# Four waits of TensorE reordered, and the fifth expert's loads released by quarters

**Profiler page.** How to read it: one execution, slowest core, us unless ns; L and a number is a source line. 1 busy time by engine, 2 the same in 40 slices (tenths; PEclk the granted TensorE clock), 3 DMA queues, 4 the chain that set the end, 5 groups by cost and what they waited for, 6 DMA issues and landing times. The chain is left out here.

```text
span 1082.6 us, 19305 instructions
## 1 busy us (share of the span) xinstructions
PE 956.9 (88%) x8138; PEld 636.5 (59%) x8138; DVE 489.6 (45%) x1235; ACT 237.7 (22%) x483; POOL 4.7 (0%) x11
## 2 busy tenths in 40 slices
PE   9999999999999999999999998867776667776686
PEld 7987567764489999644676545534433334443343
DVE  4792956543385556556237655322212222112222
ACT  2016213451121111001212033221121222121222
POOL 0100000000000000000000000000000000000000
PEclk9999999999999999999999999998888888888888
DMA  9644320035344444753204889999999999999996
GB/s 361 269 181 159 143 92 2 2 150 209 128 154 158 156 156 166 297 197 126 108 1 180 334 304 417 422 427 432 427 427 428 428 430 427 427 430 429 427 428 259
DMA packets 26396, 289.61 MB, mean 268 GB/s; under 512 B 3015, under 2 KB 4648, under 8 KB 8424
## 3 DMA queue, kind: packets, MB, share of 16 engines
q1 hardware_dynamic: 26344, 288.86, 65.4%
HBM read 287.80 MB, written 1.05 MB: 267 GB/s over the span
## 5 line engine op out<-in xcount | busy, mean ns | idle before, releaser
L421 PE MATMUL ps<-sb_ring,sb_own 128*32 128x256 f32 x1936 | 159.1, 490 | 101.8 <-DMA sb_ring<-w_exp 99.2
L421 PEld LDWEIGHTS ps<-sb_ring,sb_own 128*32 128x32 f32 x1936 | 82.9, 139 | 175.6 <-issue 102.7
L2573 DVE TENSOR_TENSOR sb_own<-sb_own,ps 128x128 f32<-128x128 f32 x32 | 9.2, 287 | 314.9 <-ACT sb_own L1753 314.9
L1173 PE MATMUL ps<-sb_nsa,sb_ring 128*128 128x128 f32 x640 | 74.7, 275 | 0.0
L1173 PEld LDWEIGHTS ps<-sb_nsa,sb_ring 128*128 128x128 f32 x640 | 73.1, 192 | 0.0
L441 PE MATMUL ps<-sb_ring,sb_own 128*32 128x256 f32 (+1 forms) x1024 | 60.3, 375 | 3.5 <-DVE sb_own L2573 2.7
L1764 ACT ACTIVATE sb_own<-ps 128x256 f32<-128x256 f32 x32 | 12.3, 385 | 211.6 <-PE ps L421 211.6
L1173 PE MATMUL ps<-sb_hT,sb_ring 128*128 128x128 f32 x480 | 56.9, 275 | 0.0
L1173 PEld LDWEIGHTS ps<-sb_hT,sb_ring 128*128 128x128 f32 x480 | 55.3, 192 | 0.1
L747 PE MATMUL ps<-sb_ring,sb_hT 128*128 128x512 f32 (+1 forms) x128 | 49.9, 546 | 0.0
L441 PEld LDWEIGHTS ps<-sb_ring,sb_own 128*32 128x32 f32 x1024 | 30.7, 109 | 29.4 <-issue 11.2
(11 more groups left out here) (548 smaller groups left out, 1484.9 us busy)
## 6 DMA issues: line engine op xcount, KB each, us to landing
sb_ring<-w_exp SPq DMA_DIRECT2D x90, 2048.0 KB, 22.1
sb_ring<-w_in SPq DMA_DIRECT2D x13, 2048.0 KB, 8.2
sb_ring<-w_gu SPq DMA_DIRECT2D x11, 2048.0 KB, 7.9
sb_ring<-w_dn SPq DMA_DIRECT2D x10, 1024.0 KB, 6.4
sb_ring<-w_out SPq DMA_DIRECT2D x4, 2048.0 KB, 10.1
sb_ring<-w_branch SPq DMA_DIRECT2D x2, 2048.0 KB, 8.2
sb_ring<-w_in SPq DMA_DIRECT2D x2, 1024.0 KB, 9.3
sb_ring<-cmp_w SPq DMA_DIRECT2D x1, 2048.0 KB, 7.9
```

Source lines behind the costliest of these rows:

```text
L421: m = pe.matmul(ps[group(j), 2, 0:256], hgT[:, k, :], w[j // 2][k][:, (j % 2) * 256:(j % 2 + 1) * 256], start=(k == 0), stop=(k == KT - 1))
L1173: m = pe.matmul(out[:, i, :], w[:, k, i * P:(i + 1) * P], h[:, k, :], start=start and i == 0 and k == 0, stop=(k == KT // 2 - 1), skip_gro ...
```

**Timings so far.**

| what | value |
| --- | --- |
| median of three runs | 1083.79 us |
| the profiled execution's own time | 1084.42 us |
| its span | 1082.6 us |
| TensorE matmul busy | 956.9 us (88%) |
| VectorE, ScalarE busy | 489.6 us, 237.7 us |
| DMA | 289.61 MB, mean 268 GB/s |

**Reference program.**

```python
# layer 1
h = rms_norm(x, mix_norm_gain)
proj = jnp.einsum('bsd,de->bse', h, w_in)          # qkv, gates, attention inputs
...
u = lax.linalg.triangular_solve(ia, v * beta[..., None], left_side=True, lower=True, unit_diagonal=True)
...
hid = jax.nn.silu(jnp.einsum('bnlgd,ldh->bgnh', blocks, w1))   # compress_blocks
# layer 2, mixer
z = x1 * v
z = bidirectional_long_conv(z, h_fwd, h_bwd) + z * f_bias.astype(jnp.float32)
...
y = head_rmsnorm(jnp.concatenate([y_hyena, y_fourier], axis=-1), mix_g).astype(x.dtype)
return x + y @ w_out
# layer 2, experts: each token goes to its group's two best of 32
def expert_block(args):
    e, rows_tok, rows_w = args
    xb = tok[rows_tok]
    a = xb @ w_gate[e]
    u = xb @ w_up[e]
    y = (jax.nn.silu(a) * u) @ w_down[e]
    return (y * rows_w[:, None].astype(y.dtype)).astype(tok.dtype)
```

**Patch.** It has five parts. The first half of the first weights is loaded as two quarters, and the first projection runs in three parts. Attention step 0 runs before the waits for `projected_out` and `inverse_started`, ahead of the inverse's first level, and no longer inside it. The transposes of z run inside the last Hyena projection, between its two column tiles. One of the eight k-tiles of the output projection's Fourier half that ran before the convolution runs after it. The first expert's gate and up matmuls signal after two and after four of their eight k-tiles, and the fifth expert's loads into the two slots go out as three pieces each (two, two and four k-tiles).

```diff
@@ the first load
-                    sp.dma_start(dst[:, 0:2048], dram["w_in"][0][:, K_LO]...).then_inc(sig("w_in0_loaded"), 16)
+                    for q in range(2):
+                        sp.dma_start(dst[:, q * 1024:(q + 1) * 1024], dram["w_in"][0][:, 2 * q:2 * q + 2]...)\
+                          .then_inc(sig(f"w_in0_{q}_loaded"), 16)
@@ the fifth expert's loads
+            def load_fourth(n, first, end, signal):
+                sp.dma_start(ring[:, ITEM_SLOTS[0][n], first * DE:end * DE], fourth[:, n * 4096 + first * DE:n * 4096 + end * DE]).then_inc(sig(signal), 16)
+
+            for i in range(2):
+                sp.wait_ge(sig("first_tiles_used"), i + 1)
+                for n in (2, 0):
+                    load_fourth(n, 2 * i, 2 * i + 2, "fourth_loaded")
             sp.wait_ge(sig("item_gu_made"), 1)
-            load_part(0, 4, 2, ITEM_SLOTS[0][2])
-            load_part(0, 4, 0, ITEM_SLOTS[0][0])
+            for n in (2, 0):
+                load_fourth(n, 4, KT, f"item0_{n}_loaded")
@@ the first projection
-            pe.wait_ge(sig("w_in0_loaded"), 16)
-            for part in range(2):
-                if part:
+            for part, tiles in enumerate((range(0, 2), range(2, 4), range(4, KT))):
+                if part < 2:
+                    pe.wait_ge(sig(f"w_in0_{part}_loaded"), 16)
+                else:
@@ the inverse
-            pe.wait_ge(sig("projected_out"), 8)
             pe.wait_ge(sig("kd_ready"), since("kd_ready", 1))
-            pe.wait_ge(sig("inverse_started"), 4)
...
+            attention_step(0)
+            pe.wait_ge(sig("projected_out"), 8)
+            pe.wait_ge(sig("inverse_started"), 4)
             for n in range(N_LEVEL):
...
-                attention_step(2 * n)
+                if n:
+                    attention_step(2 * n)
@@ the mixer
+            def turn_z():
+                pe.wait_ge(sig("z_ready"), since("z_ready", 1))
+                pe.wait_ge(sig("u2_out"), 4)
+                for b in range(NB):
+                    transposes(4 + b, [zT[:, ct, b * P:(b + 1) * P] for ct in range(NHT)], "z_turned")
...
                 for i in range(2):
+                    if n == 5 and i:
+                        turn_z()
...
             project_hyena(5)
-            pe.wait_ge(sig("z_ready"), since("z_ready", 1))
-            pe.wait_ge(sig("u2_out"), 4)
-            for b in range(NB):
-                transposes(4 + b, [zT[:, ct, b * P:(b + 1) * P] for ct in range(NHT)], "z_turned")
...
-            project_mixed([(0, 0), (0, 1)], range(NHT, KT), y_fo, True, False)
+            project_mixed([(0, 0)], range(NHT, KT), y_fo, True, False)
+            project_mixed([(0, 1)], range(NHT, KT)[:3], y_fo, True, False)
             pe.wait_ge(sig("prod_ready"), since("prod_ready", 1))
...
             m.then_inc(sig("conv_made"), 1)
+            project_mixed([(0, 1)], range(NHT, KT)[3:], y_fo, False, False)
             project_mixed([(1, 0)], range(NHT, KT), y_fo, True, False)
@@ the experts on TensorE
-                item_gate_up(tiles).then_inc(sig("item_gu_made"), 1)
+                if first:
+                    for at in (range(0, 2), range(2, 4)):
+                        item_gate_up(tiles, at).then_inc(sig("first_tiles_used"), 1)
+                item_gate_up(tiles, range(4 if first else 0, KT)).then_inc(sig("item_gu_made"), 1)
...
+            pe.wait_ge(sig("fourth_loaded"), 64)
             with pe.Fori(0, N_EXP // 2 - 3) as i:
```

More of the change, by code:

```diff
@@ L531, in _ @@
                 elif n == 0:
-                    sp.dma_start(dst[:, 0:2048], dram["w_in"][0][:, K_LO].rearrange("p k n -> p (k n)")).then_inc(sig("w_in0_loaded"), 16)
+                    for q in range(2):
+                        sp.dma_start(dst[:, q * 1024:(q + 1) * 1024], dram["w_in"][0][:, 2 * q:2 * q + 2].rearrange("p k n -> p (k n)"))\
+                          .then_inc(sig(f"w_in0_{q}_loaded"), 16)
                     dst, src = dst[:, 2048:], dram["w_in"][0][:, K_HI].rearrange("p k n -> p (k n)")
@@ L667, in _ @@
             sp.dma_start(x_flat, last[:, 4096:4096 + 4 * DE]).then_inc(sig("last_up0_loaded"), 16)
+            fourth = dram["w_exp"][4].rearrange("p i n -> p (i n)")
+            def load_fourth(n, first, end, signal):
[4 more added lines that the diff above has]
+                    load_fourth(n, 2 * i, 2 * i + 2, "fourth_loaded")
             sp.wait_ge(sig("item_gu_made"), 1)
-            load_part(0, 4, 2, ITEM_SLOTS[0][2])
-            load_part(0, 4, 0, ITEM_SLOTS[0][0])
+            for n in (2, 0):
+                load_fourth(n, 4, KT, f"item0_{n}_loaded")
             sp.wait_ge(sig("item_gu_made"), 2)
@@ L790, in _ @@
                 for ct in range(4):
-                    for k in range(4 * part, 4 * part + 4):
+                    for k in tiles:
                         m = pe.matmul(ps[:, 4 + ct // 2, (ct % 2) * T:(ct % 2 + 1) * T], w[:, k, ct * P:(ct + 1) * P], h_raw[:, k, :],
                                       start=(k == 0 and ct % 2 == 0), stop=(k == KT - 1), skip_group_check=True)
-                    if part and ct % 2:
+                    if part == 2 and ct % 2:
                         m.then_inc(sig("qkv_projected"), 1)
```

**Predicted.** TensorE was taken as the bound up to about 645 us, the DMA engines from the fifth expert's weights on. Orders of 2.7 us plus 2.2 us for the early release made 4.9 us, nearly all kept: 1079.1 us, range 1077.7 to 1081.2.

**Effect.** Run time stayed within half a per cent, down by 0.29%.

| | before | after |
| --- | --- | --- |
| median | 1084.4 us (1083.48 to 1085.12, 7 runs) | 1080.43 us (1080.19 to 1083.76, 7 runs) |
| span of the profiled execution | 1082.6 us | 1078.6 us |
| start of the first expert's gate and up | 644.85 us | 640.63 us |

The median before is now over seven runs; over the three taken first it was 1083.79 us. The ratio is 0.9971, with a 95% interval of 0.996 to 0.9981. The kernel is faster by 3.1 us by the ratio and by 4.0 us by the medians. The profiled execution is 4.0 us shorter.

A forecast was written before the change was run, and what follows sets the result against it.

The forecast's parts named there:

- That the stage is bound by the DMA engines and follows its start: From the fifth expert's weights on, DMA engines bound at 417 to 432 GB/s; an earlier stream start is nearly all kept.
- The sizes of the orders: TensorE's upstream waits: 0.75 + 0.8 + 0.74 + 0.43 = 2.7 us, the stream starting that much earlier.
- The first projection: First projection's wait for its half of the weights: quarters arrive sooner, 0.75 us gained.
- The inverse's first levels: Waits for ScalarE (0.69 us) and VectorE (0.56 us) filled by moving attention work ahead; 0.8 us counted.
- an allowance for a later inverse chain: At the inverse, its own chain moves later, so only 0.8 of the 1.25 us was counted.
- The transposes of z: Fourier product's wait for transposed z: the transposes get half a projection behind them, 0.74 us gained.
- The step behind the convolution: TensorE's 0.73 us wait after the convolution: one matmul moved behind it fills about 0.43 us.
- The early release: Fifth expert's first load released after 16 of 64 matmuls, 2.7 us earlier; 2.2 us counted as gain.
- the queue at one later release: Second expert's release, not moved: the shorter queue may run dry before it, so 2.2 us counted of 2.7.
- The cost of more, smaller loads: Fifth expert's two 2 MB loads become six; if four extra each cost a 2 us pause, 8 us lost, 1086.9 us.

The follow-up runs named there:

- halves: Against the changed kernel, one early release after four of eight tiles and four loads of 1 MB in place of six pieces; 1080.25 us, ratio 0.9962.

**Why the prediction was right about the direction and wrong about where the gain comes from.**

The forecast was 1079.1 us (1077.7 to 1081.2), 4.7 us less than before: nearly all of a sum of 4.9 us, 2.7 us by the reordered places of TensorE and 2.2 us by the early release of the fifth expert's loads. Measured were 1080.43 us against 1084.4, ratio 0.9971 (0.996 to 0.9981), so 3.1 to 4.0 us less. That the time lies in the range is luck, since two errors lean against each other: the orders were sized too small and the release too large.

**The main cause.** TensorE reaches the first expert 4.22 us earlier (644.85 to 640.63 us), and the DMA-bound stage behind it moves with it. Some 0.4 us of the lead is the first projection's earlier start in this execution, which the change can't be credited with; 3.8 us come from the inverse, z and the step behind the convolution, where TensorE's waits of 0.69, 0.56, 0.54, 0.74 and 0.73 us are gone. With the orders alone and the fifth expert's loads left whole and late, the kernel took 1080.76 us, ratio 0.9962 (0.9948 to 0.9976). With the early releases alone it took 1084.68 us, ratio 1.0002 (0.9993 to 1.0011).

**That the stage is bound by the DMA engines and follows its start** was right for the start of TensorE's stage and for a later start of the loads. With the orders alone the stage started 3.6 us earlier and the profiled execution was 3.5 us shorter; with the fifth expert's loads then held back by 4.1 us the kernel took 4.4 us more (1085.19 against 1080.76 us).

**The sizes of the orders** were the first step that missed, 2.7 us forecast and 4.2 us measured; outside the first projection 2.0 forecast and 3.8 measured. The parts, as the lead that the two timelines show at the next common place:
- The first projection: 0.75 us forecast, nothing shown. It starts 0.43 us earlier in the profiled execution (10.60 against 11.03 us), but in the kernel with the early releases alone, whose first weights come in the old two halves, it starts at 10.65 us, and in the six profiled kernels with the new parts it starts between 10.57 and 11.21 us. In five of these six the quarter of the weights came in time and the input did not: in the changed kernel TensorE waited 0.89 us for the second half of x and 0.51 us for VectorE's scaled copy of it. In the sixth it still waited 0.62 us for the weights. So the wait mostly moved from one load to another.
- The inverse's first levels: 0.8 us forecast for two waits of 0.69 and 0.56 us, with an allowance for a later inverse chain; measured 2.0 us (lead 0.40 us at the projection ahead of the inverse, 141.50 against 141.10 us, and 2.40 behind the first levels, 157.05 against 154.65 us). Both waits went in full, and a third of 0.54 us, ahead of the second level's products, went too. The allowance was not needed.
- The transposes of z: 0.74 us forecast, 0.9 measured (lead 2.38 us at the second Fourier product, 573.95 against 571.57 us, and 3.28 at the forward transform, 584.35 against 581.07 us).
- The step behind the convolution: 0.43 us forecast, 0.96 measured (lead 4.24 us at the next product, 609.42 against 605.18 us). One product of the program stands as two records in the trace, each of which adds 0.43 us (16 records for eight products), so the one that was moved is worth 0.86 us: after the change there are 10 records behind the convolution, taking 4.46 us, where 8 took 3.60. That fills the whole wait of 0.73 us.

**The early release** was the step that failed: 2.2 us forecast, nothing measured (alone it took 1084.68 us, with an interval from 0.8 us faster to 1.2 us slower). A head start of the loads was taken to last, and it does not. The loads did go out as forecast, 1.1 us after the start of the first gate and up and not 3.7, and the empty time of the DMA engines shrank. The forecast then checked the queue at one later release, the second expert's, and took half a microsecond for it. It is thin at the later ones too. The head start, 1.6 us at the fifth expert's second load, was 0.4 us three loads later and zero after six (46.8 us after the start of the stage in both kernels). Behind the releases at 652.6, 672.8 and 677.7 us the stream moved 370, 367 and 344 GB/s and not 428. At the first of them, the second expert's, the last load queued landed 3.8 us later, and in the kernel before 5.4 us later; there the stretch behind the release moved 433 GB/s:

```profile
657.50:660.00 2.50, 2.18 (x26) 1.34 (x22) 2.29 (x7) 0.66 (x2) 0.00 (x0) 1.00 1.01 433
```

When half of each of three later loads, which hang on two releases, was released early as well, the stretches behind those two came up to 406 and 423 GB/s and the head start lived on, 1.7 us at the eighth load. The eighth load's release had been left alone, and the lead outlived it; behind the ninth's, left alone too, the DMA engines fell to 315 GB/s at 0.87 busy, the lead was 0.3 us at the ninth load and gone at the tenth, and the kernel took 1080.41 us. So a head start is given back at releases that TensorE makes at its own pace, though not in full at each of them.

**The cost of more, smaller loads**, the strongest way to slower in the forecast (8 us for four added loads), was far off. The same six pieces sent after the full gate and up moved 365 GB/s where the two whole loads moved 433, and put the second load back by 0.8 us; the kernel took 1080.57 us, no more than with whole loads. The Trainium skill, page "DMA: Bandwidth & Descriptors", section "Bandwidth", gives, for transfers issued from GpSimd, 341 GB/s for 1 MB and 425 for 16 MB, and advises batches of 1 MiB and more. The traces, with loads issued from SyncE, agree in kind: pieces of 0.5 MB at 346 to 369 GB/s, pieces of 1 MB in a full queue at 423.

**What stays open.** The slow stretches report a DMA share near 1 and yet fewer bytes, and the profile does not part the 16 engines. That the quicker engines run out of queued work there while the slower ones end the load before is argued from the places of these stretches, not shown. Two things don't fit it neatly: with whole loads and no early release one stretch (676 to 678.5 us) moved only 367 GB/s, at a release that came 5.0 us before the last queued load landed, and the slow stretch behind the eighth load's release, told above, cost no head start. It is also open why the pieces' lag of 0.8 us was gone by the tenth load, and whether halves, whose thirteenth load landed 0.7 us ahead of the orders alone, are really a little better: 1080.25 us is within the spread.

**What to carry to other kernels.**

In this stage a release moved earlier did not pay, as later releases, left where they were, took the head start back; so count the bytes that are still queued at each release until the steady state, not at the first one alone. In front of this DMA-bound stage, each microsecond that the compute engine came earlier was worth about a microsecond (3.6 us for 3.5), and small waits next to independent work were where to find it. Count what is moved in the trace's records per product of the program before giving it a time.

**What the runs showed of the hardware.**

- A DMA share near 1 does not tell the rate: stretches of 2.5 us moved 344 to 370 GB/s at a share of 0.95 to 1.01, against about 428 GB/s in the full stream.
- Loads of 0.5 MB with 4 KB in each partition moved 346 to 369 GB/s, loads of 1 MB with 8 KB in each partition 423, loads of 2 MB 426 to 433.
- With nothing queued ahead and a second load issued 0.4 us behind it, a 2 MB load had landed 7.6 us after its issue (the orders alone, and the same with the late start) and 8.9 us after it (the kernel before). That is 2.7 and 4.0 us more than the 4.9 us between two landings in the full stream. The Trainium skill, page "DMA: Bandwidth & Descriptors", section "Anatomy of one DMA", puts the fixed part of a transfer issued from GpSimd at about 2 us, most of it the receipt of the last byte; an estimate by its formula is 2.0 us + 2097 KB at 436 KB per us = 6.8 us, and the measured times, of loads issued from SyncE, are 0.8 and 2.1 us more.
